# A two-layer streaming encoder: the sample's layer-0 projections moved ahead by kind, the next layer's weights issued in parts

## The edit

The sample's projections by the "V", "k", "q" and "u" weights move from the start of the last round into round 6, each behind tile 7's projections of that kind. "ga" and "gp" stay at the start of the last round. Each of the blocks "k", "o" and "z" is issued on its own, once the weights of layer 0 that it overwrites have been used. To make this possible `WA` is laid out by kind, the sample's small tiles move into buffer `h`, and its input loads a round earlier. The gate weights `Wg`, their bias and gain live outside the layers and load in round 2 to 3. The fence no longer covers the row stores `d_y0` to `d_y3`; the readers of those rows and buffers wait for them instead.

```diff
-EARLY_W1 = ("k", "o", "z")
+EARLY_W1 = ("o", "k", "z")
...
-            after(2 if item[1] >= 4 * NMT - 4 else 3, "res", item[1])
+            after(2 if item[1] >= 4 * NMT - 8 else 3, "res", item[1])
...
     def sample_items():
-        items = [("pool_p", NMT - 1, 0), ("s_hT",)] + [("s_feat", kind) for kind in ("q", "k", "u", "ga", "gp")]
-        items.append(("call", ("s_cv",)))
-        items += [("s_tok", kind) for kind in ("ut", "kt", "V")]
-        items.append(("call", ("early_w1",)))
+        items = [("pool_p", NMT - 1, 0), ("s_feat", "ga"), ("s_feat", "gp"), ("call", ("s_cv",)), ("call", ("early_w1", "z"))]
         items += [("kTc", blk) for blk in range(4)]
...
+        if r == NMT - 3:
+            items.append(("call", ("s_xl",)))
         if r == NMT - 2:
-            items.insert(len(items) - 3, ("call", ("s_x",)))
+            items.insert(items.index(("kt", r + 1, 2)) + 1, ("call", ("s_x",)))
+            items.insert(items.index(("k", r + 1, 0)), ("call", ("s_h",)))
+            items.insert(items.index(("k", r + 1, 1)) + 1, ("s_hT",))
+            at = items.index(("k", r + 1, 3)) + 1
+            items[at:at] = [("s_tok", "V"), ("s_feat", "k"), ("s_tok", "kt")]
+            items.insert(items.index(("q", r + 1, 1)) + 1, ("call", ("early_w1", "k")))
+            at = items.index(("u", r + 1, 3)) + 1
+            items[at:at] = [("s_feat", "q"), ("s_feat", "u"), ("s_tok", "ut")]
+            items.insert(items.index(("gp", r + 1, 1)) + 1, ("call", ("early_w1", "o")))
...
         def fence(q, layer):
             for s in S.values():
-                if layer == 0 and s.name in ["d_x1s"] + ["d_w1" + kind for kind in EARLY_W1 + LATE_W1]:
+                if layer == 0 and s.name in ["d_x1s", "d_y0", "d_y1", "d_y2", "d_y3"] + ["d_w1" + kind for kind in EARLY_W1 + LATE_W1]:
                     continue
                 q.wait_ge(s.sem, marks.get(("fence", layer, s.name), 0))
...
-            W0 = WA[:].rearrange("p (k f) -> p k f", k=8)
+            W0 = {kind: WA[:, 8 * co:8 * co + 4096].rearrange("p (k f) -> p k f", k=8) for kind, co in W0_COL.items()}
...
+                    elif s == ("pool", 2):
+                        q.wait_ge(*S["v_pool"].at(0, 3))
+                        e.memset(Wg[:], 0.0).then_inc(*S["g_set"].tick("Wg0"))
+                        q.wait_ge(*S["g_set"].now())
+                        e.dma_start(out=Wg[:, :, 0:4], in_=w1in[:, :, 5124:5128]).then_inc(*S["d_w1g"].tick(0))
+                        e.dma_start(out=Wg[:, :, 32:36], in_=w1in[:, :, 5120:5124]).then_inc(*S["d_w1g"].tick(1))
+                        sums(2, 2, uT, 512, range(3))
...
                     elif s[0] == "early_w1":
-                        q.wait_ge(*S["pe_bank"].at("s_tok", "V"))
-                        for kind in EARLY_W1:
-                            e.dma_start(out=W1[kind], in_=w1in[:, :, W1_COL[kind]:W1_COL[kind] + D]).then_inc(*S["d_w1" + kind].tick(0))
+                        kind = s[1]
+                        q.wait_ge(*S["pe_bank"].at(*{"k": ("s_tok", "kt"), "o": ("s_tok", "ut"), "z": ("s_feat", "gp")}[kind]))
+                        e.dma_start(out=W1[kind], in_=w1in[:, :, W1_COL[kind]:W1_COL[kind] + D]).then_inc(*S["d_w1" + kind].tick(0))
...
-            xq = sb1("xq1", [128, 2, D])
...
+                        q.wait_ge(*S["d_y%d" % res_at(c)].in_layer(0, c))
                         e.dma_start(out=xr[:, sl2(c), :], in_=x1d[c * 128:(c + 1) * 128, :]).then_inc(*S["d_x1%d" % sl2(c)].tick(c))
...
-                e.memset(Wg[:], 0.0).then_inc(*S["g_set"].tick("Wg0"))
-                q.wait_ge(*S["g_set"].now())
-                e.dma_start(out=Wg[:, :, 0:4], in_=w1in[:, :, 5124:5128]).then_inc(*S["d_w1g"].tick(0))
-                e.dma_start(out=Wg[:, :, 32:36], in_=w1in[:, :, 5120:5124]).then_inc(*S["d_w1g"].tick(1))
```

More of the change, by code:

```diff
@@ L641, in build_nc @@
         gpre_t = st.enter_context(nc.sbuf_tensor("gpre_t", [128, 2, 8], F32))
+        Wg = st.enter_context(nc.sbuf_tensor("Wg", [128, 8, 36], BF16))
+        gml_t = st.enter_context(nc.sbuf_tensor("gml_t", [128, 8], F32))
+        bgc = st.enter_context(nc.sbuf_tensor("bgc", [36, 1], F32))
+        xq = st.enter_context(nc.sbuf_tensor("xq", [128, 2, D], F32))
+        hT_qT = st.enter_context(nc.sbuf_tensor("hT_qT", [128, 8, 512], BF16))
         W1 = {kind: WA[:, n * 8192:(n + 1) * 8192].rearrange("p (k f) -> p k f", k=8) for n, kind in enumerate(EARLY_W1)}
@@ L672, in build_nc @@
             h = sb0("h", [128, 2, D], BF16)
-            hT = sb0("hT", [128, 8, 512], BF16)
+            hT = hT_qT
             uT = sb0("uT", [128, 4, 528])
@@ L685, in build_nc @@
             ysb = sb0("ysb", [128, D])
-            xq = sb0("xq", [128, 2, D])
             junk = sb0("junk", [128, D], BF16)
@@ L690, in build_nc @@
             pscale_t = sb0("pscale_t", [128, 4])
-            corr_t = sb0("corr_t", [128, 4, 16])
+            corr_t = Wg[:].rearrange("p k f -> p (k f)")[:, 0:128].bitcast(F32).rearrange("p (g t) -> p g t", g=4)
             twos = sb0("twos", [128, 64], BF16)
@@ L702, in build_nc @@
             maskf = ysb[:, 0:256].rearrange("p (d q) -> p d q", d=2)
[L704 to L709, removed]
+            hTs = h[:, 1, 512:768].rearrange("p (k t) -> p k t", k=8)
+            qTs = h[:, 1, 768:896].rearrange("p (g t) -> p g t", g=4)
+            kTs = h[:, 1, 896:1024].rearrange("p (g t) -> p g t", g=4)
+            hf0 = h[:, 0, :].bitcast(F32)
+            uTs = hf0[:, 0:192].rearrange("p (g t) -> p g t", g=4)
+            tgs = hf0[:, 192:448].rearrange("p (k g t) -> p k g t", k=2, g=4)
+            rrs = hf0[:, 448:480]
             gaTs = gaK[:, 0, 0, 0:4 * NS].rearrange("p (c t) -> p c t", c=4)
@@ L774, in feat @@
                 def feat(key, out, kind, c, rhs):
-                    co = W0_COL[kind] + c * 128
                     for kc in range(8):
-                        i = e.matmul(out=out, lhsT=W0[:, kc, co:co + 128], rhs=rhs[:, kc, :], start=kc == 0, stop=kc == 7)
+                        i = e.matmul(out=out, lhsT=W0[kind][:, kc, c * 128:(c + 1) * 128], rhs=rhs[:, kc, :], start=kc == 0, stop=kc == 7)
                     return i
                 def tok(key, kind, lhs, nt):
-                    co = W0_COL[{"kt": "k", "ut": "u"}.get(kind, kind)]
+                    w = W0[{"kt": "k", "ut": "u"}.get(kind, kind)]
                     q.wait_ge(*w_of(kind))
@@ L784, in tok @@
                     for kc in range(8):
-                        i = e.matmul(out=bank(key)[0:nt, :], lhsT=lhs[:, kc, :], rhs=W0[:, kc, co:co + 512], start=kc == 0, stop=kc == 7)
+                        i = e.matmul(out=bank(key)[0:nt, :], lhsT=lhs[:, kc, :], rhs=w[:, kc, :], start=kc == 0, stop=kc == 7)
                     i.then_inc(*S["pe_bank"].tick(key))
@@ L997, in act0 @@
                     elif kind == "pool_p":
-                        q.wait_ge(*S["d_o0"].at("v", 3))
+                        q.wait_ge(*S["d_o0"].at("pool_s"))
                         from_bank(s, ostg[0:15, 0, :], bank(s)[0:15, :])
@@ L1015, in act0 @@
                         e.activation(out=junk[0:NS, :], in_=xr[0:NS, 0, :], func=AF.Square, scale=1.0 / 32.0, accum_out=ms[0:NS, 32:33]).then_inc(*S["a_sq"].tick("s"))
+                    elif kind == "s_h":
                         q.wait_ge(*S["g_rs"].at("s"))
+                        q.wait_ge(*S["pe_hT"].at("hT", 4 * NMT - 2))
                         e.activation(out=h[0:NS, 0, :], in_=xr[0:NS, 0, :], func=AF.Copy, scale=rs[0:NS, 32:33]).then_inc(*S["a_h"].tick("s"))
@@ L1029, in act0 @@
                         src = bank(s)[:, 0:4 * NS].rearrange("p (c t) -> p c t", c=4)
-                        q.wait_ge(*S["v_gate"].at("ga", NMT - 1, 3))
+                        q.wait_ge(*S["v_hT"].at("s"))
                         if s[1] in ("u", "q", "k"):
@@ L1039, in act0 @@
                             q.wait_ge(*S["v_V"].at("s"))
-                            q.wait_ge(*S["d_o0"].at("pool_s"))
+                            q.wait_ge(*S["d_o0"].at("v", 3))
                         elif which == "ut":
-                            q.wait_ge(*S["d_o0"].at("pool_p"))
+                            q.wait_ge(*S["d_o0"].at("v_s"))
                         else:
@@ L1246, in dve0 @@
                     elif kind == "s_hT":
-                        q.wait_ge(*S["v_gate"].now())
                         hT_out(s, hTs[:, :, :], NS, "s")
@@ L1327, in post @@
                     e.tensor_tensor(out=prs[0:nt, par, 1:2], in0=prs[0:nt, par, 0:1], in1=nhalf[0:nt, :], op=ALU.pow).then_inc(*S["g_prs"].tick(g))
-                def load_w(name, dst, cols):
-                    e.dma_start(out=W0[:, :, cols], in_=dst).then_inc(*S[name].tick(0))
                 e.memset(nhalf[:], -0.5).then_inc(*S["g_set"].tick("nhalf"))
@@ L1334, in pool0 @@
                     co = W0_COL[kind]
-                    e.dma_start(out=W0[:, :, co:co + 512], in_=w0in[:, :, co:co + 512]).then_inc(*S["d_w" + kind].tick(0))
```

(31 more changed lines are left out.)

## The computation

```python
def reference(x_prompt, x_sample, cache_pool, cache_k, cache_v, state_C, state_n, state_m, ...):
    for layer in range(2):
        # layer 0: even_mixer, layer 1: odd_mixer; each for the prompt and for the sample
        yp, ... = mixer(rmsnorm(xp, norm_pre[layer]), *wts)
        ys, ... = mixer(rmsnorm(xs, norm_pre[layer]), *wts, caches or state)
        xp = xp + rmsnorm(yp, norm_post[layer])
        xs = xs + rmsnorm(ys, norm_post[layer])

def even_mixer(h, w_in, ...):                        # D = 1024
    u, q, k, v, g_pool, g_att = split(h @ w_in)      # six blocks of 512 columns
    pool_out = multi_scale_pool(u, ...)              # windows 2, 4, 8, 16
    att = band_attention(q, k, v, table)             # own 64-frame chunk and 8 before, 8 heads
    mixed = concatenate([pool_out * silu(g_pool), att * silu(g_att)])
    return mixed @ w_out, new_pool, new_k, new_v

def odd_mixer(h, w_in, b_gate, gain, w_out, state):
    q, k, v, o, z, gates = split(h @ w_in)           # five blocks of 1024 columns, 8 gate columns
    h, C, n, m = mlstm_chunks(q, k, v, gates, state) # matrix memory per head
    out = layernorm(h) * gain * sigmoid(o) * silu(z)
    return out @ w_out, C, n, m
```

## Where the time went without the edit

| | before |
|---|---|
| median of 3 runs | 1,709.97 us (lowest 1,702.56) |
| profiled execution, its own time | 1,702.06 us |
| span of the slowest core (core 2) | 1,700.3 us |
| spans of the 8 cores | 1,689.9 to 1,700.3 us |
| PE (TensorE matmul) busy | 1,505.7 us, 89% of the span |
| PEld (TensorE weight load) busy | 777.7 us, 46% |
| DVE (VectorE) busy | 1,000.2 us, 59% |
| ACT (ScalarE) busy | 865.4 us, 51% |
| POOL (GpSimd) busy | 272.3 us, 16% |

### Profiler output for the unedited kernel

How to read it: one execution, slowest core, us unless ns; L and a number is a source line. 1 busy time by engine, 2 the same in 40 slices (tenths; PEclk the granted TensorE clock), 3 DMA queues, 4 the chain that set the end, 5 groups by cost and what they waited for, 6 DMA issues and landing times.

```text
span 1700.3 us, 31293 instructions; the slowest of 8 cores (1689.9 to 1700.3 us)
## 1 busy us (share of the span) xinstructions
PE 1505.7 (89%) x9561; PEld 777.7 (46%) x9737; DVE 1000.2 (59%) x2202; ACT 865.4 (51%) x1450; POOL 272.3 (16%) x500
## 2 busy tenths in 40 slices
PE   4699999999999977517899999999999999999994
PEld 2244444444444443303455554555545545455452
DVE  1066565665666555403467576775757757677475
ACT  3255656556565544214366455564555645555442
POOL 2021232213131222200011010110101101011010
PEclk9799999999999988858899999999999999999997
DMA  9811322332231327991111121111211112110112
GB/s 184 158 42 59 100 88 66 98 99 88 63 100 68 98 63 154 201 200 29 38 57 63 50 76 50 63 63 50 75 50 64 63 50 76 50 50 38 38 50 75
DMA packets 54995, 133.92 MB, mean 79 GB/s; under 512 B 11821, under 2 KB 23237, under 8 KB 54578
## 3 DMA queue, kind: packets, MB, share of 16 engines
q1 hardware_dynamic: 36194, 109.75, 19.3%
q0 software_dynamic: 18640, 22.17, 9.0%
HBM read 115.86 MB, written 38.21 MB: 91 GB/s over the span
## 4 chain that ended last, share of the span: by engine, by line
PE 48%; DVE 3%; issue 3%; another core or an unknown queue 2%; ACT 1%; DMA 1%; POOL 0%; DVEq 0%; ACTq 0%; POOLq 0%; SPq 0%
PE pD L1599 39%; PE pD L1574 3%; PE pR L1650 2%; PE pS L1625 1%; PE pU L1663 1%; PE pS L1663 1%; PE pR L1655 1%; PE pS L1639 1%; DVE AC L1854 1%; DMA xr<-x1d 1%; DVE sg L1925 0%; DVE AC L1866 0%; DVE gmx L1868 0%; DVE AC L1878 0%
## 5 line engine op out<-in xcount | busy, mean ns | idle before, releaser
L1599 PE MATMUL pD<-WA,hT 128*128 128x512 bf16 (+1 forms) x1540 | 376.2, 383 | 3.7 <-DVE hT L1823 0.8
L777 PE MATMUL pD<-hT,WA 128*128 128x512 bf16 x998 | 232.8, 381 | 6.5 <-DMA WA<-w0in 3.6
L1599 PEld LDWEIGHTS pD<-WA,hT 128*128 128x128 bf16 (+1 forms) x1584 | 152.1, 98 | 161.4 <-issue 12.0
L1007 ACT ACTIVATE ex<-pS 128x1024 bf16<-128x1024 f32 (+3 forms) x156 | 154.1, 988 | 53.1 <-PE pS L832 50.5
L1224 DVE TENSOR_TENSOR ex<-ex,WB 128x512 bf16<-128x512 bf16 (+2 forms) x156 | 78.2, 501 | 169.8 <-ACT ex L1007 169.6
L777 PEld LDWEIGHTS pD<-hT,WA 128*128 128x128 bf16 x1024 | 96.4, 98 | 123.2 <-issue 16.5
L785 PE MATMUL pD<-WA,hT 128*128 128x512 bf16 x527 | 129.4, 390 | 25.4 <-DMA WA<-w0in 16.2
L792 PE MATMUL pD<-W0out,mixedT 128*128 128x512 bf16 (+1 forms) x499 | 125.6, 393 | 11.2 <-DVE mixedT L1232 6.9
L1599 PE MATMUL pD<-WB,hT 128*128 128x512 bf16 (+1 forms) x513 | 131.6, 398 | 0.8
L1599 PE MATMUL pD<-hT,WB 128*128 128x512 bf16 (+1 forms) x560 | 128.4, 381 | 2.9 <-issue 2.0
L1599 PE MATMUL pD<-WB,outT 128*128 128x512 bf16 (+1 forms) x507 | 125.7, 383 | 1.0 <-issue 0.2
(11 more groups left out here) (219 smaller groups left out, 2478.5 us busy)
## 6 DMA issues: line engine op xcount, KB each, us to landing
xr<-x1d SPq DMA_DIRECT2D x32, 512.0 KB, 3.4
xq<-x1d SPq DMA_DIRECT2D x32, 512.0 KB, 4.3
yp<-xq SPq DMA_DIRECT2D x32, 512.0 KB, 2.9
xr<-xp SPq DMA_DIRECT2D x30, 512.0 KB, 4.2
xq<-xp SPq DMA_DIRECT2D x28, 512.0 KB, 5.9
x1d<-xq SPq DMA_DIRECT2D x28, 512.0 KB, 3.3
WA<-w0in POOLq DMA_DIRECT2D x6, 1024.0 KB, 41.6
WA<-w1in POOLq DMA_DIRECT2D x3, 2048.0 KB, 50.4
```

Of the source, the lines that this page charges most:

```text
L777: i = e.matmul(out=out, lhsT=W0[:, kc, co:co + 128], rhs=rhs[:, kc, :], start=kc == 0, stop=kc == 7)
L1007: e.activation(out=ex[:, b, :, c0:512], in_=pS[:, :, c0:512], func=AF.Exp, scale=0.125).then_inc(*S["a_exp"].tick(s[1:]))
L1599: i = e.matmul(out=out, lhsT=lhs, rhs=rhs, start=kc == 0, stop=kc == 7)
```

## Measured

New time over old: 0.989, so faster.

The changed kernel takes 1,689.45 us (median of 4 runs, 1,687.75 to 1,690.08) against 1,707.46 us for the kernel before (median of 3 runs, 1,702.56 to 1,709.97). The ratio is 0.989, with a 95% interval of 0.987 to 0.992: faster by 1.1%, about 18 us, where 39 had been forecast. A few executions run slower, with one die at a lower granted clock wherever the cores are on record, and are left out of every comparison: a fourth run of the kernel before (1,860.02 us) and nine of the runs made for the experiments. The profiled execution took 1,687.75 us. Its slowest core is core 4, with a span of 1,686.0 us.

The account below looks back on a forecast made before the run. The prediction took full DMA engines, not TensorE, to bound the hand-over between layers. Gains of 25 to 32 us, 5 at the fence and about 5 of short waits, less a few, made about 39 from about 1,703: 1,664 us, range 1,643 to 1,688.

Parts of the forecast that it names:

- The forecast's sum: Whole kernel: 25 to 32 us, plus 5, plus about 5, less a few, about 39 us off about 1,703.
- less a few: Last round of layer 0: a few us lost because attention has fewer projections to hide under.
- gate wait: Hand-over to layer 1: TensorE's 36.0 us wait for the gate weights, of which 25 to 32 us would be gained.
- 5 at the fence: Hand-over: a fence no longer waiting for the last row stores takes perhaps 5 us off 15.6.
- rows that layer 1 reads back: Hand-over: rows ScalarE's square awaits (31.8 us) would land near 740 us, replacing part of the gate wait.
- The gate weights now load in round three, so the 36.0 us go as such: Hand-over: loading the gate weights early removes their 36.0 us wait itself, though not all of it comes back.
- short waits: Start of layer 0's last round: about 5 us of short waits would be gained.
- The strongest way to slower: Round six grows 26 us, last round shrinks by nothing, late rows keep the gap: about 1,715 us; chance of slower 0.04.

## Looking back

### Why the prediction was wrong: layer 0 paid for the move

The main cause. The change is faster by 18 us because the hand-over from layer 0 to layer 1 shrank from 96.0 to 65.5 us (medians of 8 cores, from layer 0's last matmul to the first gate matmul of tile 0), and by no more because layer 0 grew by 15.7 us: 9.2 in round six and 6.5 in the last round. The forecast's sum had the first; for the longer round six it had no term, and for the last round a small gain. (The stages add up to -14.5 us and the two profiled executions differ by 14.3; the profiled execution of the kernel before, 1,702.06 us, is its fastest.) The sum's terms also make 35 to 42 us "less a few", so that 39 leaves the few out, and its start of about 1,703 us was the time of the fastest run of the kernel before, some 4 us under the median.

**The hand-over, forecast to gain 25 to 32 us of the gate wait and 5 at the fence: 30.5 us, at the lower end.** The rows that layer 1 reads back, expected near 740 us, let ScalarE go on at 752 us on core 4, after a wait of 12.9 us, where it had been 31.8 us on the slowest core of the kernel before; they did replace part of the gate wait. From layer 0's last matmul to layer 1's first transpose it now takes 12.3 us instead of 16.2, so 3.9 us where 5 had been expected of the freer fence. No run changed the fence alone, so what these are worth to the whole is not shown.

**"The gate weights now load in round three, so the 36.0 us go as such": the wrong part of the change was credited.** With the gate weights early but the sample's projections and the blocks "k", "o" and "z" late, the hand-over still took 89.3 us: the gate wait was replaced by one of 29.3 us behind the rows read back, and the kernel gained 0.45% instead of 1.1%. With the three blocks early and the gate weights late it took 71.9 us. So the early blocks are worth 23.8 us and the early gate weights 6.4, each with the other in place. The trace of the kernel before could have told it: on its slowest core (start, duration and idle time before it in us) ScalarE's wait for the rows ended only 3.7 us before TensorE's wait for the gate weights, so whatever needed those rows had little to gain from the gate weights alone.

```profile
766.30 1.06 ACT L1713 ACTIVATE junk<-xr 128x1024 bf16<-128x1024 f32 x1 [31.81 <-DMA xr<-x1d]
```

```profile
770.01 0.41 PE L1599 MATMUL pD<-hT,Wg 128*36 128x32 bf16 x8 [35.99 <-DMA Wg<-w1in]
```

The 36.0 us named the transfer that stood last in a full queue (behind six blocks of layer 1's weights, where the forecast counted five); the limit was the DMA work itself, 0.98 to 1.05 busy in every 20 us from 660 to 760 us.

The Trainium skill ("DMA: Bandwidth & Descriptors", Issuing engines are not separate DMA queues) says that transfers run on the same 16 DMA engines and interleave whichever engine started them. The traces agree: the rows are read through SyncE's queue, the weights through GpSimd's, and yet ScalarE waited 31.8 us for rows in the crowd and 12.9 us with three blocks out of it.

**The step that failed: layer 0, forecast to gain about 5 us of short waits less a few for the attention, with nothing for the longer round six. It lost 15.7.**

- Round six was full: TensorE busy 77.32 of 78.90 us on core 4. What was put into it lengthened it. With one matmul of eight left in the moved projections the round fell from 88.1 to 82.1 us. Of the 9.2 us, 6.0 are thus shown to be seven eighths of these matmuls. The other eighth and the sample's transposes would make about 1.4 us by their durations; the remaining 1.8 or so were not separated.
- Where they came from, the same matmuls cost half as much. With one matmul of eight left in them in the kernel before, its last round fell from 99.6 to 96.6 us, by 3.0. TensorE is busy 78.30 of 101.70 us there on core 4: the round had idle time to put part of them in.
- The last round did not keep even those 3 us. Its first ten of 20 score groups (the matmuls of queries by keys) took 31.2 us instead of 34.8, much of the 5 us that had been forecast; from there to layer 0's end it took 74.7 instead of 64.7. With the moved items gone from its list, pooling steps that are placed by counting items had slipped by two to nine score groups, and in the in-order queues of GpSimd and VectorE they held up the attention. Issued within one score group of their old places, they brought the second part back to 67.4 us, the round from 106.1 to 95.5 us and the kernel to 1,679 us. That slip cost 10 us and is the largest single part of what was missing. What keeps the second part 2.7 us longer than before is open.

**The strongest way to slower: half of it happened, by luck and at another price.** It said that the last round, bound by its attention chain, would shrink by nothing and round six grow by the moved projections' 26 us. The last round did not shrink, but because of the slip, which the forecast had not seen: without the slip it is 4.1 us shorter than before. The 26 us came from adding up single durations of 0.176 and 0.379 us, and those overlap. Two of the moved feature projections, and the next token one, as core 4 of the changed kernel shows them (start and duration in us):

```profile
593.79 1.76 PE L790 MATMUL pD<-h,WA 128*128 128x32 bf16 x64
595.49 1.90 PE L798 MATMUL pD<-WA,h 128*32 128x512 bf16 x8
```

The 64 matmuls take 1.76 us together, so they start every 25 ns: (1.76 - 0.18) / 63. The six moved projections (three of 32 such matmuls, three of 8 longer ones) are about 3 x 0.9 + 3 x 1.9 = 8.4 us, a third of the price that was set. (With the 26 us in it the forecast's 1,715 would also need 14 us of gains that it does not name.)

The Trainium skill ("TensorE: Matmul & The Clock Gate", Wait — 56ns, not 53.3ns?) gives a floor of about 25 ns from one small matmul's start to the next; the 25 ns here agree.

### What to carry to other kernels

Work moved out of a stage with idle time into a full one costs more than it gives back (6.0 us against 3.0 here), so price both ends: the PE time over the span of each round says which is which. When items leave a list by whose count other steps are placed, compare the order of every engine afterwards, not only that of the items moved. And a long wait for one small transfer is not its price (36.0 us here, worth 6.4): ask what the engine would wait for next if that transfer came at once.

### What the runs showed of the hardware

A duration in the profile is not a price when instructions overlap: matmuls of 32 columns last 176 ns each and start 25 ns after one another, while those of 512 columns last 379 ns and eight of them take 1.90 us, one start every 0.22 us. The 2 MB blocks of weights that were issued one at a time landed in a median of 18.0 us after their issue (core 4 of the changed kernel, first line), where three issued together had taken 48.1 on the same core of the kernel before (second line):

```profile
WA<-w1in POOLq DMA_DIRECT2D x3, 2048.0 KB, 18.0
```

```profile
WA<-w1in POOLq DMA_DIRECT2D x3, 2048.0 KB, 48.1
```

TensorE's granted clock stayed at 0.95 to 1.00 in the fuller round six. From 680 to 700 us it was 0.61, between its levels of 1.2 and 2.4 GHz; TensorE was busy 10.80 us of these 20, and 12.21 us of the 20 before.
